# A hybrid decoder block on eight cores: one instruction block, an order from forward and backward passes, first index heads and state sums on GpSimd, and one write of the unselected marks brought over by transfers

## The chip, the cores and the metric

The kernel runs on 8 cores of one Trainium2 chip. Each core computes one of the 8 batch rows, with no traffic between cores. The metric is device time of the slowest core in microseconds (us); the number compared is the median over the runs. A core has TensorE (PE) for matmuls, VectorE (DVE), ScalarE (ACT) and GpSimd (POOL) for elementwise work, and SyncE (SP), which here only issues transfers.

## The reference, cut to what matters

```python
h = _rms(x, norm1_g)
u, q, k, v, qi, ki, wi, gates = split(h @ w_in)
y_ssm = _s5_branch(u)             # complex diagonal scan over 2048 positions, 32 groups x 64 states, gelu, gate
q, k, ki = rms per head
# per block of 128 queries:
rel    = relu(einsum('bqhd,bsd->bqhs', qi, ki))          # 4 index heads
iscore = einsum('bqhs,bqh->bqs', rel, wi * w_scale)      # -inf where key > query
idx    = top_k(iscore, 256)                              # the 256 best keys of each query
y_att  = softmax(q . k[idx] / 8) @ v[idx]                # 8 heads, one shared k and v
x = x + (sigmoid(g1) * (y_ssm @ Wps) + sigmoid(g2) * (y_att @ Wpa)) @ w_out
x = x + (silu(h2 @ Wg) * (h2 @ Wu)) @ Wd                 # h2 = rms(x), 2816 wide
```

One core has 2048 positions, 16 query tiles of 128. Tiles 0 and 1 see at most 256 keys, so they need no selection.

## The kernel before, in words

**Two parts.** `phase_front` loads x, normalizes it, computes u, q, k, v and the index vectors for all 16 tiles, and builds the tables of the state-space branch. Then `phase_main` does all else. Each part is a `with nc.Block()` of its own, so all five engines end the first before any starts the second; at the end of the front SP waits for every store of q, qi and normalized x and for the second copy of the keys.

**The state-space branch (S5)** comes first in the main part. Per step n of 8: `stm` (PE) makes the inputs of the states, `r1` (DVE, two multiplies out of PSUM, L1750 and L1751), `r2` (two sums of 256 columns, L1757 and L1758), `scn` (two scans, L1764), and `bk` (two multiplies L1775, L1776 and two sums L1780, L1781, which write the states). All of r1 to bk are on DVE. Two sets of buffers (`pbuf`) alternate, so r1 of n waits for bk of n-2. Then `ym`, `gx`, `ys`, `ye`, `gl`, `gs` (PE and ACT, L1464 to L1490) and 16 gated outputs `yo` (DVE, L1789).

**Selection.** Query tiles 2 to 15 form 7 pairs k = 0 to 6. For each tile and each chunk of up to 512 keys, `ix` (PE, L1405) makes two index heads at once, `re` (ACT, L1574) applies relu into `RR`, and `ad` (DVE) weighs and sums: L1738 multiplies the first head, L1741 and L1742 add the others. `mk` (L1794) adds the causal mask on the diagonal tile. Then a search of 32 steps finds each query's threshold bit by bit: `cD` on DVE (L1805) counts keys of the pair's even tile, `cA` on ACT (L1586) those of the odd tile, and `up` on POOL (L1941 to L1946, four ops on 2 columns) makes the next candidate for both. Each step needs the one before. `gt` and `fx` end the search, `sg` (ACT), `e1` and `e2` (DVE, a scan over the ties, L1827) settle ties, and `eq` (L1836) marks unselected keys: one op per half of the rows, as the marks go to rows 64 to 127 of one key tile `UK` and to rows 0 to 63 of the other, beside the keys. So the score matmul adds -30000 to an unselected key by itself (`MQ` holds the constant rows, set at L1712 at the start of the main part).

**Attention** of a tile: per key tile `sh` and `s` (PE, L1416, L1420), `eh` and `ex` (ACT, exp, L1599, L1603), `pv` (PE, L1431); then `oh` (DVE), `ot` (PE), `ya` (ACT, L1611).

**The dense part** works in 4 blocks of 512 positions: gates and projections `m0` to `m3` (PE, L1507; block b waits for ya of tile 4b+3 at its first m2), `ma` (POOL, L1923), `op` (L1518), norm, `g` and `u` (L1538), `dn` (L1552). Weights are converted to bf16 by transfers that POOL issues (`cv`) and come in through SP.

**The order.** `make_plan` lists every step with an engine, an assumed duration, what it waits for and a priority; `Planner.run` walks forward in assumed time and takes, among the steps that can start within 0.25 us, the one of least priority. Each engine then executes its list strictly in that order. All engines' queues are in order, SP's as well: a waiting transfer holds back those behind it.

## Time and profile before

| what | value |
|---|---|
| median of 3 runs (lowest, highest) | 1405.53 us (1400.9, 1410.84) |
| the profiled execution | 1400.27 us |
| its span, slowest core (core 5) | 1398.6 us |
| spans of the 8 cores | 1381.8 to 1398.6 us |
| granted TensorE clock, core 5 | 0.875 |
| busy PE, DVE, ACT, POOL | 1096.8, 939.6, 819.4, 311.6 us |

The profile is of one execution. Busy time of an engine is time in which an instruction executed; waits, branches and the issue of transfers don't count. Times in the views are counted from the span's start. "L12" is line 12 of the kernel before. The granted clock is the share of TensorE's full 2.4 GHz.

### The profile page before, as it was taken

What the parts mean: (1) busy time and instruction counts of PE and PEld (TensorE: products, weight loads), DVE (VectorE), ACT (ScalarE), POOL (GpSimd) and SP (SyncE); (2) the same over time, 40 slices, a digit from 0 to 9 for tenths busy, and PEclk for the clock granted to TensorE, in tenths of its full rate; (3) what the DMA queues carried; (4) which work ended last, traced back from release to release, by engine and by line L of the source; (5) the groups of instructions that cost most, each with busy time, mean ns of one, the idle gap of its engine ahead of it and who ended that gap; (6) DMA issues with size and microseconds to landing.
All of it is one profiled execution on the core that took longest, in us unless ns stands there. A gap on an engine that the chain in (4) does not pass through costs nothing.

```text
span 1398.6 us, 24175 instructions; the slowest of 8 cores (1381.8 to 1398.6 us)
## 1 busy us (share of the span) xinstructions
PE 1096.8 (78%) x6632; PEld 516.7 (37%) x6632; DVE 939.6 (67%) x1487; ACT 819.4 (59%) x1372; POOL 311.6 (22%) x1088
## 2 busy tenths in 40 slices
PE   0688662248759789987588798986979999797999
PEld 0345331114323334433233444432434444333444
DVE  5799655783758879887988699879867881123111
ACT  4656342346757677658986876877887635313110
POOL 0001000453226432223462131225211100010000
PEclk9999975556859889998698899999979999998999
DMA  6955647545948942433142142345313445442411
GB/s 144 246 124 84 95 94 113 97 95 86 168 132 203 213 131 101 173 131 129 40 173 70 59 155 91 106 157 182 140 61 120 154 130 207 187 187 90 144 53 60
DMA packets 54322, 179.22 MB, mean 128 GB/s; under 512 B 9696, under 2 KB 24288, under 8 KB 43616
## 3 DMA queue, kind: packets, MB, share of 16 engines
q1 hardware_dynamic: 43824, 147.80, 32.2%
q0 software_dynamic: 8736, 29.24, 14.2%
q8 instruction: 57, 0.93, 0.3%
q10 hardware_dynamic: 1632, 0.65, 0.2%
q14 instruction: 73, 0.60, 0.1%
HBM read 188.49 MB, written 42.99 MB: 166 GB/s over the span
## 4 chain that ended last, share of the span: by engine, by line
PE 53%; issue 8%; DVE 8%; ACT 7%; POOL 3%; DMA 3%; SPq 0%; POOLq 0%; ACTq 0%; DVEq 0%
PE psall L1538 20%; PE psall L1552 10%; PE psall L1507 8%; PE psall L1518 4%; ACT arena L1586 3%; PE psall L1431 2%; DVE arena L1805 2%; PE psall L1416 2%; PE psall L1420 2%; DMA arena<-qi_scratch 1%; DVE arena L1836 1%; DMA arena<-q_scratch 1%; DVE arena L1827 1%; PE psall L1490 1%; PE psall L1405 1%
## 5 line engine op out<-in xcount | busy, mean ns | idle before, releaser
L1586 ACT ACTIVATE arena<-arena 128x1792 uint8<-128x1792 f32 (+6 forms) x224 | 303.7, 1356 | 81.8 <-POOL arena L1943 76.7
L1805 DVE TENSOR_SCALAR_CACHE_REDUCE arena<-arena 128x384 uint8<-128x384 f32 (+6 forms) x224 | 312.9, 1406 | 48.4 <-POOL arena L1943 45.0
L1538 PE MATMUL psall<-arena 128*128 128x512 bf16 x1408 | 321.9, 386 | 6.6 <-ACT arena L1662 6.4
L1538 PEld LDWEIGHTS psall<-arena 128*128 128x128 bf16 x1408 | 137.8, 99 | 174.7 <-issue 20.1
L1507 PE MATMUL psall<-arena 128*128 128x512 bf16 x768 | 179.6, 390 | 13.7 <-DVE arena L1859 10.2
L1552 PE MATMUL psall<-arena 128*128 128x512 bf16 x704 | 164.1, 386 | 4.4 <-DVE arena L1891 4.4
L1941 POOL TENSOR_SCALAR arena<-arena 128x2 int32<-128x2 f32 x210 | 54.9, 262 | 426.5 <-DVE arena L1805 242.5
L1891 DVE TENSOR_TENSOR arena<-arena,psall 128x512 bf16<-128x512 f32 x88 | 60.2, 687 | 82.6 <-PE psall L1538 76.7
L1507 PEld LDWEIGHTS psall<-arena 128*128 128x128 bf16 x768 | 74.7, 100 | 110.0 <-issue 30.1
L1599 ACT ACTIVATE arena<-psall 128x512 bf16<-128x512 f32 x136 | 81.1, 596 | 52.7 <-PE psall L1416 50.8
L1552 PEld LDWEIGHTS psall<-arena 128*128 128x128 bf16 x704 | 68.1, 99 | 89.7 <-issue 15.2
L1603 ACT ACTIVATE arena<-psall 128x512 bf16<-128x512 f32 x136 | 80.8, 594 | 33.3 <-PE psall L1420 31.9
L1574 ACT ACTIVATE arena<-psall 128x1024 f32<-128x1024 f32 (+3 forms) x76 | 69.2, 911 | 49.2 <-PE psall L1405 44.5
L1431 PE MATMUL psall<-arena 128*128 128x65 bf16 x1088 | 59.7, 201 | 30.3 <-ACT arena L1603 30.2
L1431 PEld LDWEIGHTS psall<-arena 128*128 128x128 bf16 x1088 | 52.2, 103 | 71.6 <-issue 54.2
L1416 PE MATMUL psall<-arena 128*128 128x512 bf16 x136 | 56.1, 413 | 28.0 <-DVE arena L1836 14.7
L1859 DVE SCALAR_TENSOR_TENSOR arena<-arena,psall 128x512 f32<-128x512 f32 x64 | 43.5, 685 | 49.3 <-PE psall L1507 34.8
L1923 POOL TENSOR_TENSOR arena<-arena 128x512 bf16<-128x512 f32 x32 | 40.7, 1271 | 144.3 <-DVE arena L1859 141.6
L1518 PE MATMUL psall<-arena 128*128 128x512 bf16 x256 | 65.1, 413 | 6.5 <-POOL arena L1923 6.5
L1420 PE MATMUL psall<-arena 128*128 128x512 bf16 x136 | 56.1, 413 | 12.6 <-ACT arena L1574 12.4
L1942 POOL TENSOR_TENSOR arena<-arena 128x2 int32<-128x2 int32 x210 | 58.2, 277 | 31.8 <-POOL arena L1941 1.0
L1640 ACT ACTIVATE arena<-psall 128x512 f32<-128x512 f32 x64 | 37.8, 591 | 45.6 <-PE psall L1507 42.9
(247 smaller groups left out, 1593.8 us busy)
## 6 DMA issues: line engine op xcount, KB each, us to landing
arena<-wgu_scratch SPq DMA_DIRECT2D x44, 1024.0 KB, 5.4
arena<-wm_scratch SPq DMA_DIRECT2D x32, 768.0 KB, 7.0
arena<-x SPq DMA_DIRECT2D x32, 512.0 KB, 6.6
arena<-wd_scratch SPq DMA_DIRECT2D x16, 1024.0 KB, 6.3
arena<-wo_scratch SPq DMA_DIRECT2D x8, 1024.0 KB, 6.0
y<-arena SPq DMA_DIRECT2D x32, 256.0 KB, 2.3
arena<-wd_scratch SPq DMA_DIRECT2D x8, 768.0 KB, 5.5
wgu_scratch<-w_ffn_gate POOLq DMA_DIRECT2D x5, 1024.0 KB, 14.0
```

What stands on the lines that cost most here:

```text
L1416: e.matmul(ps[P.ring_idx[st] % 2], lhsT=UK[qt % 2][0][:, tsl(kt)], rhs=MQ[qt % 2][:, 0, :], start=True, stop=True).then_inc(s_mm.sem, s_mm ...
L1420: e.matmul(ps[P.ring_idx[st] % 2], lhsT=UK[qt % 2][1][:, tsl(kt)], rhs=MQ[qt % 2][:, 1, :], start=True, stop=True).then_inc(s_mm.sem, s_mm ...
L1431: i = e.matmul(ps[2 + h // 4][:, (h % 4) * 65:(h % 4) * 65 + 65], lhsT=pt[:, tsl(h)], rhs=vaug[:, kt, :], start=False, stop=(kt == qt), sk ...
L1507: i = e.matmul(bank(st), lhsT=w[:, o0 + 128 * kc:o0 + 128 * kc + 128], rhs=src[:, kc, :], start=(kc == 0), stop=(kc == n - 1))
L1518: i = e.matmul(bank(st), lhsT=MG[:, kc, tsl(t)], rhs=w[:, kc, :], start=(kc == 0), stop=(kc == 7))
L1538: i = e.matmul(bank(st), lhsT=w[:, kc, :], rhs=XB[:, kc, :], start=(kc == 0), stop=(kc == 7))
L1552: i = e.matmul(bank(("dn", b, nh, t, 0)), lhsT=HT[:, fc, tsl(t)], rhs=w[:, j, :], start=(fc == 0), stop=(fc == NFC - 1))
L1574: e.activation(out=RR[P.ring_idx[st] % 2][:, :, 0:w], in_=psall[:, 0:1024].rearrange("p (a b) -> p a b", a=2)[:, :, 0:w], func=AF.Relu).th ...
L1586: e.activation(out=jk[:, 0:width(qt)], in_=isc[qt], func=AF.Sign, bias=bias, accum_out=CNT[:, k, 1:2]).then_inc(ca.sem, ca.up((k, j)))
L1599: e.activation(out=half(st, 0), in_=bank8(("sh", qt, kt)), func=AF.Exp, scale=0.125).then_inc(ex.sem, ex.up(("h", qt, kt)))
L1603: e.activation(out=half(("eh", qt, kt), 1), in_=bank8(("s", qt, kt)), func=AF.Exp, scale=0.125).then_inc(ex.sem, ex.up((qt, kt)))
L1805: e.tensor_scalar(out=jk[:, 0:width(qt)], in0=isc[qt], scalar1=thr, scalar2=float(KSEL - width(PAIR[k][1])), op0=ALU.is_ge, op1=ALU.add, a ...
```

## The change

- **One block.** The two parts' functions are called one after the other in one `nc.Block`. What the block's end had guaranteed is now waited for one by one (`Seam`): for example PE waits for the q and k evictions of tile 15 before its first index matmul, DVE's r1 of n = 1 waits for four stores of index queries and the table copies. The front's ring of index queries `QI` has 4 buffers in place of 2. The `MQ` constants become a step `mq` inside the order.
- **Order.** `Planner.run(4)`: after the forward walk, a backward walk ranks each step by how late it may start, a forward walk with these ranks follows, four times; the order whose assumed end is earliest is used. Engines, durations and lines of steps stay the planner's own numbers. The front's order does not change.
- **GpSimd takes work from DVE:** the first head's multiply becomes step `aw` (38 of them), the causal mask `mk` (14), the sums `r2` and the last two sums of `bk` (16 and 16 ops). DVE keeps `bp`, the two multiplies of bk.
- **Unselected marks:** for pairs 0 to 5, `eq` is one op over 128 rows, in place of the signs, and a new SP step `dm` brings the two halves of rows to the two key tiles by two transfers. It waits for the marks and for the last score matmul of tile qt-2. Attention of the tile waits for the transfers. Pair 6 stays as before.

```diff
-            add("DVE", "ad", ("ad", qt, c0, hp), (0.72 + 2.0e-3 * w) if hp else (0.62 + 1.6e-3 * w), [("re", qt, c0, hp)], prio=0.4 if k == 0 else 1)
+            if hp == 0:
+                add("POOL", "aw", ("aw", qt, c0), 0.2 + 0.95e-3 * w, [("re", qt, c0, 0)], prio=0.4 if k == 0 else 1)
+            add("DVE", "ad", ("ad", qt, c0, hp), (0.72 + 2.0e-3 * w) if hp else (0.36 + 1.0e-3 * w), [("re", qt, c0, hp) if hp else ("aw", qt, c0)], prio=0.4 if k == 0 else 1)
...
-        add("DVE", "s5", ("r2", n), 0.8, [], prio=0.6)
-        add("DVE", "s5", ("scn", n), 1.25, [], prio=0.6)
-        add("DVE", "s5", ("bk", n), 2.0, [], prio=0.6)
+        add("POOL", "s5", ("r2", n), 1.5, [("r1", n)], prio=0.4)
+        add("DVE", "s5b", ("scn", n), 1.25, [("r2", n)], prio=0.5)
+        add("DVE", "s5b", ("bp", n), 1.4, [("scn", n)], prio=0.5)
+        add("POOL", "s5b", ("bk", n), 1.5, [("bp", n)], prio=0.4)
...
-    return P.run()
+    return P.run(4)
...
+                    e.wait_ge(tie.sem, tie.at(("e2", k, g)))
+                    if k < NP - 1:
+                        e.scalar_tensor_tensor(out=SGN[qt], in0=CUM[:, 0:width(qt)], scalar=RS[:, k, g:g + 1], in1=SGN[qt], op0=ALU.is_gt, op1=ALU.is_gt).then_inc(u_ok.sem, u_ok.up(qt))
...
+                elif kind == "dm":
+                    qt = st[1]
+                    e.wait_ge(u_ok.sem, u_ok.at(qt))
+                    e.wait_ge(s_mm.sem, s_mm.at((qt - 2, qt - 2)))
+                    for h in range(2):
+                        rows = slice(64 * h, 64 * h + 64)
+                        e.dma_start(out=UK[qt % 2][h][rows, 0:width(qt)], in_=SGN[qt][rows]).then_inc(u_in[qt % 2].sem, 16)
...
+    def dve(e):
+        dve_front(e)
+        dve_main(e)
```

**Order, place 1: DVE at the start of the S5 steps.** Before (L1750, L1751 are r1, L1757, L1758 r2, L1764 the scans, L1738 and L1742 index sums, L1775 to L1781 bk):

```order
L1750 TENSOR_TENSOR arena<-psall,arena 128x512
L1751 TENSOR_TENSOR arena<-psall,arena 128x512
L1757 TENSOR_TENSOR arena<-arena 128x256
L1758 TENSOR_TENSOR arena<-arena 128x256
L1764 SCALAR_TENSOR_TENSOR arena<-arena 128x256 x2
L1738 TENSOR_SCALAR arena<-arena 128x384
L1742 SCALAR_TENSOR_TENSOR arena<-arena 128x384
L1775 TENSOR_TENSOR arena<-arena 128x512
L1776 TENSOR_TENSOR arena<-arena 128x512
L1780 TENSOR_TENSOR arena<-arena 128x2x128
L1781 TENSOR_TENSOR arena<-arena 128x2x128
```

and in the changed kernel (L1836, L1837 are r1, L1843 the scans, L1820 and L1821 index sums, L1854 and L1855 bp, L1875 the count cD):

```order
L1836 TENSOR_TENSOR arena<-psall,arena 128x512
L1837 TENSOR_TENSOR arena<-psall,arena 128x512
L1836 TENSOR_TENSOR arena<-psall,arena 128x512
L1837 TENSOR_TENSOR arena<-psall,arena 128x512
L1843 SCALAR_TENSOR_TENSOR arena<-arena 128x256 x2
L1821 SCALAR_TENSOR_TENSOR arena<-arena 128x384
L1820 SCALAR_TENSOR_TENSOR arena<-arena 128x384
L1821 SCALAR_TENSOR_TENSOR arena<-arena 128x384
L1854 TENSOR_TENSOR arena<-arena 128x512
L1855 TENSOR_TENSOR arena<-arena 128x512
L1821 SCALAR_TENSOR_TENSOR arena<-arena 128x512
L1875 TENSOR_SCALAR arena<-arena 128x384
```

r1 of two steps now stands together, the sums are gone, and the first index sum stands behind the first scan as before.

**Order, place 2: POOL at the same place.** Before (L653 are the weight conversions, from L1930 the first search update):

```order
L653 DMA wgu_scratch<-w_ffn_gate 256x2048
L653 DMA wgu_scratch<-w_ffn_up 256x2048
L1930 TENSOR_SCALAR arena<-arena 128x2
L1931 TENSOR_SCALAR arena<-arena 128x2
L1932 TENSOR_SCALAR arena<-arena 128x2
```

and in the changed kernel (L2003, L2004 are r2, L2030 the first head's multiply aw, L2035 the mask mk, L2012, L2013 bk):

```order
L714 DMA wgu_scratch<-w_ffn_gate 256x2048
L2003 TENSOR_TENSOR arena<-arena 128x256
L2004 TENSOR_TENSOR arena<-arena 128x256
L2030 TENSOR_SCALAR arena<-arena 128x384
L2003 TENSOR_TENSOR arena<-arena 128x256
L2004 TENSOR_TENSOR arena<-arena 128x256
L2035 TENSOR_TENSOR arena<-arena 128x128
L2030 TENSOR_SCALAR arena<-arena 128x512
L2012 TENSOR_TENSOR arena<-arena 128x2x128
L2013 TENSOR_TENSOR arena<-arena 128x2x128
L2035 TENSOR_TENSOR arena<-arena 128x128
L714 DMA wgu_scratch<-w_ffn_up 256x2048
```

The sums of the states now stand on POOL in one queue with the multiplies, which wait for ACT, and with the search updates.

**Order, place 3: DVE up to the first product of block 0.** Before (L1789 x16 are the gated outputs yo, L1836 the marks of tile 3, L1805 the counts of search 1, L1859 the product):

```order
L1805 TENSOR_SCALAR arena<-arena 128x640
L1846 RECIPROCAL arena<-psall 128x8
L1849 TENSOR_TENSOR arena<-psall,arena 128x4x64 x2
L1805 TENSOR_SCALAR arena<-arena 128x640
L1789 SCALAR_TENSOR_TENSOR arena<-arena 128x512 x16
L1836 SCALAR_TENSOR_TENSOR arena<-arena 64x512 x2
L1846 RECIPROCAL arena<-psall 128x8
L1849 TENSOR_TENSOR arena<-psall,arena 128x4x64 x2
L1859 SCALAR_TENSOR_TENSOR arena<-arena,psall 128x512
```

and in the changed kernel (L1863 yo, L1875 counts of search 1, L1907 the marks of tile 3 over 128 rows, L1923 and L1926 the end of an attention tile):

```order
L1907 SCALAR_TENSOR_TENSOR arena<-arena 128x512
L1875 TENSOR_SCALAR arena<-arena 128x640
L1923 RECIPROCAL arena<-psall 128x8
L1926 TENSOR_TENSOR arena<-psall,arena 128x4x64 x2
L1875 TENSOR_SCALAR arena<-arena 128x640
L1863 SCALAR_TENSOR_TENSOR arena<-arena 128x512 x2
L1875 TENSOR_SCALAR arena<-arena 128x640
L1863 SCALAR_TENSOR_TENSOR arena<-arena 128x512 x2
L1875 TENSOR_SCALAR arena<-arena 128x640 x2
```

The marks of tile 3 no longer stand behind 16 gated outputs, and the later gated outputs alternate with counts of search 1.

## Rows read from the trace of the kernel before

**Rows 1.** Windows; busy of PE, PEld, DVE, ACT, POOL, then PEclk, DMA share, GB/s.
```profile
228.00:302.00 74.00, 21.22 (x197) 11.30 (x192) 58.65 (x132) 23.77 (x49) 30.26 (x130) 0.50 0.65 107
302.00:414.00 112.00, 79.56 (x651) 39.22 (x652) 65.37 (x130) 73.79 (x137) 30.89 (x108) 0.67 0.67 125
...
500.00:640.00 140.00, 133.64 (x729) 59.66 (x727) 118.20 (x189) 97.21 (x159) 41.10 (x171) 0.99 0.37 130
640.00:700.00 60.00, 35.15 (x186) 13.87 (x187) 53.19 (x82) 54.21 (x81) 20.88 (x86) 0.66 0.23 85
700.00:1060.00 360.00, 307.99 (x1831) 144.18 (x1830) 290.01 (x352) 279.43 (x401) 103.04 (x343) 0.92 0.34 117
1060.00:1183.00 123.00, 120.70 (x707) 56.84 (x704) 84.96 (x98) 66.92 (x95) 13.04 (x66) 1.00 0.46 155
1183.00:1399.00 216.00, 191.24 (x945) 86.52 (x941) 43.97 (x63) 47.78 (x78) 10.12 (x8) 0.94 0.35 125
```

**Rows 2.** The chain that ended last: start us, us, what.
```profile
300.37 0.74 DVE arena L1764 x2
...
355.70 13.94 PE psall L1490 x64
...
378.42 15.61 DMA arena<-q_scratch
...
413.90 5.09 PE psall L1507 x12
...
1205.65 41.43 PE psall L1507 x180
```

**Rows 3.** Timeline between the two parts: start us, us, engine, line, operation.
```profile
220.39 0.29 DVE L1167 COPY arena<-psall 128x256 bf16<-128x256 bf16 x1 [4.80 <-DMA qi_scratch<-arena]
...
221.13 4.37 SPq L1254 DMA_DIRECT2D arena<-arena  x2
...
227.70 1.93 PE L1450 MATMUL psall<-arena 128*64 128x128 bf16 x32 [12.80 <-PEq L1269]
...
235.70 0.40 DVE L1738 TENSOR_SCALAR arena<-arena 128x384 f32<-128x384 f32 x1
```

**Rows 4.** Groups of DVE by line, busy us and mean ns of one.
```profile
L1836 DVE SCALAR_TENSOR_TENSOR arena<-arena 64x384 bf16<-64x384 uint16 (+13 forms) x28 | 41.5, 1481 | 4.1 <-PE psall L1420 2.3 <-DVE arena L1828 0.4
...
L1738 DVE TENSOR_SCALAR arena<-arena 128x512 f32<-128x512 f32 (+3 forms) x38 | 18.3, 482 | 16.2 <-ACT arena L1574 15.6 <-DVE arena L1849 0.4
...
L1794 DVE TENSOR_TENSOR arena<-arena 128x128 f32<-128x128 f32 x14 | 4.1, 292 | 1.4
L1780 DVE TENSOR_TENSOR arena<-arena 128x256 bf16<-128x256 f32 x8 | 3.4, 428 | 0.9 <-DVE arena L1776 0.2
```

**Rows 5.** The nearest groups of POOL to what it takes over.
```profile
L1923 POOL TENSOR_TENSOR arena<-arena 128x512 bf16<-128x512 f32 x32 | 40.7, 1271 | 144.3 <-DVE arena L1859 141.6 <-POOL arena L1946 2.4 <-DVE arena L1805 0.2
...
L1215 POOL COPY arena<-arena 128x2048 f32<-128x2048 f32 x1 | 1.9, 1902 | 0.0
```

**Rows 6.** Timeline of DVE and POOL over one step of search 0.
```profile
261.13 0.43 POOL L1941 TENSOR_SCALAR arena<-arena 128x2 int32<-128x2 f32 x1 [0.79 <-ACT arena L1586]
261.59 1.27 DVE L1764 TENSOR_TENSOR_SCAN arena<-arena 128x256 f32<-128x256 f32 x2
261.70 0.57 POOL L1942 TENSOR_TENSOR arena<-arena 128x2 int32<-128x2 int32 x1
...
263.00 0.20 POOL L1946 TENSOR_TENSOR arena<-arena 128x2 int32<-128x2 int32 x1
...
263.97 0.36 POOL L1941 TENSOR_SCALAR arena<-arena 128x2 int32<-128x2 f32 x1 [0.78 <-ACT arena L1586]
```

**Rows 7.** DMA issues: KB each, median us from issue to landing.
```profile
arena<-q_scratch SPq DMA_DIRECT2D x32, 64.0 KB, 3.3
...
arena<-arena SPq DMA_DIRECT2D x9, 64.0 KB, 6.1
```

**Rows 8.** Waits from 500 to 1183 us: total us, times, longest.
```profile
PE psall L1416 <- DVE arena L1836: 14.7, 4, 6.9
```

More of the change, by code:

```diff
@@ L168, in run @@
+    def run(self, passes=0):
+        rank = {s: i[3] for s, i in self.info.items()}
+        ends = [(self.forward(rank), 0, rank)]
+        for n in range(passes):
+            rank = self.backward()
+            ends.append((self.forward(rank), n + 1, rank))
+        self.forward(min(ends, key=lambda e: e[:2])[2])
         return self
 MM = 0.217
-def apart_of(p, step):
-    return p.info[step][6]
 def plan_front():
@@ L675, in phase_front @@
         kk = [LO.take([128, 8, 64], BF16) for _ in range(2)]
-        QI = [LO.take([128, 2, 128], BF16) for _ in range(2)]
+        QI_LO = [LO.take([128, 2, 128], BF16) for _ in range(2)]
         sqb = [S2.take([128, 512], F32) for _ in range(2)]
@@ L685, in phase_front @@
         IOPI = S2.take([128, 33], I32)
-        QT = [S2.take([128, 2, 256], BF16) for _ in range(2)]
+        qh = [S2.take([128, 8, 64], BF16)]
+        QI = [S2.take([128, 2, 128], BF16) for _ in range(2)] + QI_LO
         rsq = S2.take([128, NT, 10], F32)
@@ L692, in phase_front @@
         junk2 = S2.take([128, 64], BF16)
-        qh = [LO.take([128, 8, 64], BF16) for _ in range(2)]
+        QT = [S2.take([128, 2, 256], BF16) for _ in range(2)]
+        qh += [LO.take([128, 8, 64], BF16)]
+        assert LO.cur == F0 + 104448
         ssq = S4.take([128, NT, 10], F32)
@@ L1313, in phase_main @@
         u_ok = sig("m_unsel")
+        u_in = [sig("m_unsel_in%d" % i) for i in range(2)]
         oh_ok = sig("m_oh")
@@ L1555, in act @@
         def act(e):
-            e.wait_ge(k_ok.sem, k_ok.at("all"))
+            e.wait_ge(front.kv_mm.sem, front.kv_mm.at(15))
+            for b in range(3):
+                e.wait_ge(blk_io[b].sem, 16)
             dumps = []
             def dump_free():
+                if not dumps:
+                    e.wait_ge(k_ok.sem, k_ok.at("all"))
                 if len(dumps) >= 2:
@@ L1689, in dve @@
         def dve(e):
-            e.wait_ge(k_ok.sem, k_ok.at("all"))
+            e.wait_ge(front.kv_mm.sem, front.kv_mm.at(15))
+            for b in range(4):
+                e.wait_ge(blk_io[b].sem, 16)
+            e.wait_ge(front.tables.sem, front.tables.at("rot"))
             dumps = []
             def dump_free():
+                if not dumps:
+                    e.wait_ge(k_ok.sem, k_ok.at("all"))
                 if len(dumps) >= 2:
@@ L1747, in dve @@
                     e.wait_ge(st_mm.sem, st_mm.at(n))
+                    if n == 0:
+                        e.wait_ge(front.q_tr.sem, front.q_tr.at(15))
+                        e.wait_ge(front.rho.sem, front.rho.at("rho0"))
+                    if n == 1:
+                        e.wait_ge(front.m0_in.sem, 128)
+                        for b in range(2):
+                            e.wait_ge(front.qi_out[b].sem, 64)
                     if n >= 2:
@@ L1825, in dve @@
                     n = width(qt)
+                    if (k, g) == (0, 0):
+                        for b in range(2):
+                            e.wait_ge(front.q_out[b].sem, 128)
                     e.wait_ge(tie.sem, tie.at(("e1", k, g)))
```

287 lines of the change are left out of this document (196 added, 91 removed).

## The prediction

> **What bounds the kernel now.** I read the windows first, then the chain of waits, then the timeline where the chain stops being TensorE's, then the groups of DVE and POOL. The windows [rows 1] show three kinds of stretch. From 228 to 302 us, PE is busy for 21.2 of 74 us and DVE for 58.7: the S5 steps and search 0 share DVE. From 302 to 414 us PE has 79.6 of 112 us, at a granted clock of 0.67. From 500 us on PE has most of the time: 133.6 of 140, 308.0 of 360, 120.7 of 123. The exception is 640 to 700 us, with 35.2 of 60 at clock 0.66, where DVE (53.2) and ACT (54.2) are both nearly full. So the end is set by PE's work plus PE's idle time, and idle time is what can be saved. After 500 us and up to 1183 us it is 6.4 + 24.8 + 52.0 + 2.3 = 85.5 us. After 1183 us only block 3 is left (216 us, PE busy 191); its products after ya of tile 15 start at 1205.65 [rows 2], and nothing of the change lies behind that point. I count no gain there.
>
> The chain [rows 2] shows where the early stretch hangs: the last scan of S5 (starts 300.37), the gate matmuls (355.70, 13.94 us), then 15.61 us of waiting for a q transfer from 378.42, then block 0's first product with attention at 413.90. Everything later is behind that last row, so I price the early part by how much earlier that row comes.
>
> **One block.** PE's first S5 matmul starts at 227.70 after an idle time of 12.80 us that the block's end made; DVE's last copy of the front waited 4.80 us for a store of index queries, and SP's last issue began at 221.13 and took 4.37 us [rows 3]. With four buffers the 4.80 us goes, and r1 of steps 0 and 1 can follow the front at once. What is late next is the index query load: the first index sum stands on DVE behind the first scan as before (place 1 of the order), needs the multiply on POOL, and that needs PE, ACT and a load that SP issues only behind its whole front queue, at about 221 us in place of 227.7. So I take 7 us from the seam (0 if the load lands late among the conversions, 12.8 if PE's whole idle time counts).
>
> **Work taken from DVE.** First heads 18.3, bk's sums 2 x 3.4, r2's two ops of the same size 2 x 3.4, mask 4.1; the marks cost 41.5 for all pairs, pairs 0 to 5 have 102 of the 133 parts of 128 columns, so 31.8, of which one of two ops goes: 15.9 [rows 4]. Sum 51.9 us of DVE's 939.6. About 20 us of it lies in S5 and pairs 0 and 1, the rest, some 32 us, after 414 us.
>
> **What POOL pays.** No row shows these ops on POOL. The nearest are 1271 ns for a sum of 512 columns and 1902 ns for a copy of 2048 [rows 5]. A sum of 256 columns is then about 0.7 us (bounds 0.64 and 1.27), 32 of them 22 us. The first heads are 133 x 128 = 17024 columns: 16 us at the copy's 0.93 ns a column, 42 at the sum's 2.5; they have one tensor input like the copy, so I take 20. With the masks POOL gets about 47 us (42 to 75) on top of 311.6. Its share is small; its queue and what it shares with DVE are what matter.
>
> **What DVE and POOL share.** In the timeline [rows 6] a POOL op on 2 columns takes 0.20 us, but 0.57 us when it meets DVE's scan, which reads two tensors from SBUF: it ends just as the first of the two scans does, and the next POOL op is held by the second. One search step there takes 263.97 - 261.13 = 2.84 us. I read it as one waiting for the other for the whole instruction. r2 and bk's sums on POOL, and scn and bp on DVE, are all of that kind; r1 (one input in PSUM) and the count (one input) are not. The step then costs, in series, 1.4 (r2) + 1.27 (scans, rows 6) + 1.37 (bp) + 1.4 (bk) = 5.4 us, plus the search updates; the old one cost 2 x 0.42 + 2 x 0.42 + 1.27 + 2 x 1.37 = 5.7 on DVE alone, plus its counts. The Trainium skill, "SBUF — State Buffer", section "SBUF: two separate sides", says the same against this change: a DVE op with two SBUF inputs and a GpSimd op that reads SBUF exclude each other for the whole instruction. The trace agrees with it (0.57 us against 0.20). If they did run beside each other, DVE's part would be 4.0 us a step; that is the basis of a rival below.
>
> **The S5 stretch.** Before, from the first index op on DVE (235.70) [rows 3] to the last scan's end (301) [rows 2] it takes 66 us. In the new order DVE has 10 counts of search 0 in this stretch in place of 21. Serial work of the 7 remaining steps: 7 x 5.4 = 38; index sums 4; multiplies and masks on POOL 3; ten updates of about 0.8 us on POOL, 8: 53, and 2 for hand-overs, 55 us. From 235.7 - 7 = 228 this ends at 283 in place of 301, 18 us earlier. Bounds: 45 us with free overlap (28 earlier), 70 if each hand-over costs more (3 earlier).
>
> **From there to block 0.** From the scan's end to the end of the gate matmuls took 370 - 301 = 69 us before, PE-bound at a low clock; I keep 66 (three index chunks moved), so 349. Search 0 has 21 steps left at 2.6 to 2.84 us, 57 us: 340, then ties and marks, 346. Before it ended at about the same time, so search 0 gives nothing, and it isn't late either. The marks of tile 3 no longer stand behind 16 gated outputs (place 3). Attention 0 to 3 with the index chunks between took 413.9 - 370 = 44 us, of which 15.6 was the q transfer [rows 2]. The q load of tile 2 now stands ahead of the first store of S5 outputs, but those of tile 3 and the marks' transfers stand behind it. I take half of the wait as saved, 8. So 349 + 44 - 8 = 385 in place of 414: 28 us with rounding (7 of it the seam's). Bounds 5 and 45.
>
> **After block 0 has started.** DVE loses 32 us of work in a stretch in which PE stands idle 85.5 us; only where DVE is what is waited for does that help, and in 640 to 700 us ACT is as full. I take a third, 11. The order: at block 0's first product search 1 has had 16 of its counts, where it had 3 (place 3). So attention 4 to 7, which wait for searches 1 and 2, come earlier against the dense work that fills PE. The idle 24.8 us of 640 to 700 and the slow clock there are what this can take; I take 10 (0 to 30). Against that stand the marks' transfers: the score matmul waited directly for L1836 in 4 places, 14.7 us [rows 8], and now a transfer lies between: 3.3 to 6.1 us by the nearest issues [rows 7], less the 1.5 us of the half op that goes. Where attention isn't waited for it costs nothing. Four to six times 1.5 to 3: -10, bounds 0 and -40, since a waiting mark also holds SP's weight loads behind it. Together +11.
>
> **Sum.** 28 + 11 = 39, rounded up by 3 for 38 first-head steps that no longer hold counts back: 42 us. 1400.27 (1398.6 and 1.7 around it) - 42 = 1358.3. The profiled run lay 5.3 below the median of 1405.53; a median should come at about 1363.
>
> **The rivals.**
> (a) GpSimd and DVE overlap, and the order pays in full. S5 ends 28 us earlier, block 0 starts 38 earlier, and 32 of the 85.5 idle us go: 1405 - 70 = 1335. For it: the idle time is there. Against: rows 6.
> (b) The early gain is swallowed. Block 0 starts early, but attention 4 to 15 come when searches 1 to 6 end, and these hang on ACT's counts, from which nothing is taken (54.2 of 60 us full). Only the seam remains: 1405 - 7 = 1398. For it: search 0 does not end earlier by my own count. Against: search 1 is 13 counts further.
> (c) Slower: POOL's queue. Each of 38 multiplies waits in it for an index matmul and a relu, with the updates of two searches behind it; DVE's own wait there was 16.2 us at 38 places [rows 4], 0.4 each. If the planner's places are wrong by 1.5 us each and the op takes 0.65, searches get 38 x 2.15 = 82 us longer. Less 28 and 11 from the other parts, and 14 for places where PE has other work meanwhile: 1405 + 29 = 1434. It decides from a mean hold of about 53 / 38 = 1.4 us. Against: the multiply stood in DVE's queue before, where it held counts just the same.
> (d) The change doesn't do what it says: the order is picked by assumed durations (POOL and DVE in parallel), and real waits take its place. That is (b) in time.
>
> **How the numbers follow.** Forecast 0.50, (a) 0.20, (b) with (d) 0.18, (c) 0.12. Faster by over 1% (below 1391.5; 1% is about what a measurement of this kernel tells from no change): the forecast, (a) and a little of (b), 0.73. Within 1%: most of (b) and the weak end of (c), 0.15. Slower: 0.12. The range must reach (a)'s 1335 partly and (b)'s 1398 fully: 1326 to 1404.
>
> **What would show it.** Right: PE's first S5 matmul near 215 to 220; scans next to r2 and bk without overlap, either side stretched; last scan near 283; block 0's first product with attention near 385; the last block as long as before, 212 us. DVE busy near 888, POOL near 359 or more. Wrong: PE idle behind POOL's multiply with updates late (c); the same 413 at block 0 (b); POOL sums of 0.7 us beside scans of 0.64 us each (a).

## The result, and the profile after

The changed kernel takes 1399.4 us in the median of all its runs, where the kernel before, run beside it, takes 1404.9. Every ratio, and every time from here on, is taken from fast runs alone, those in which neither half of the chip was held at a lower clock than the other: the ratio is then 0.9956, 95% interval 0.9941 to 0.9972, and the changed kernel's median 1398.2 us. The sign is the forecast's; of its 42 us some 6 came. The value is that of rival (b), but by luck: as shown below, neither its reason nor the 7 us that it grants to the seam came.

The windows of the profiled execution, whose span is 1398.0 us, with the columns of [rows 1] and one stretch more, the 13 us at the seam of the two parts:

```profile
215.00:228.00 13.00, 0.00 (x0) 0.00 (x0) 0.00 (x0) 0.00 (x0) 0.00 (x0) 0.50 0.98 116
228.00:302.00 74.00, 22.68 (x187) 11.37 (x187) 50.20 (x81) 19.53 (x38) 50.19 (x92) 0.50 0.53 75
302.00:414.00 112.00, 82.97 (x633) 39.39 (x632) 59.43 (x128) 78.30 (x156) 53.32 (x166) 0.67 0.71 108
...
500.00:640.00 140.00, 112.15 (x592) 50.51 (x590) 117.28 (x184) 104.94 (x165) 61.56 (x188) 0.89 0.46 124
640.00:700.00 60.00, 51.46 (x308) 23.04 (x306) 52.19 (x76) 52.63 (x78) 30.19 (x99) 0.98 0.52 171
700.00:1060.00 360.00, 310.95 (x1893) 146.85 (x1894) 283.29 (x343) 289.93 (x414) 133.69 (x360) 0.94 0.38 126
1060.00:1183.00 123.00, 118.91 (x716) 56.66 (x715) 69.89 (x83) 56.38 (x90) 6.80 (x34) 1.00 0.43 147
```

Three things stand in it. At the seam no engine does anything while the DMA engines are 98% busy. From 228 to 302 us POOL has 50.2 us where it had 30.3 [rows 1], as much as DVE. And PE's idle time from 500 to 1183 us is 27.9 + 8.5 + 49.1 + 4.1 = 89.5 us, against 85.5 before: it only moved, out of 640 to 700 us (24.8 to 8.5) into 500 to 640 us (6.4 to 27.9). Half of the latter is one wait. PE waits for block 0's normalization (L1954), which stands on DVE behind the tie scans of search 1 and counts of later searches:

```profile
522.69 1.01 PE L1602 MATMUL psall<-arena 128*128 128x128 bf16 x8 [13.80 <-DVE arena L1954]
```

The chain that ended last, in the columns of [rows 2]:

```profile
210.55 26.80 DMA arena<-qi_scratch
244.09 1.99 POOL arena L2030
...
391.45 2.98 PE psall L1583 x8
413.90 1.58 POOL arena L2030
...
1206.00 40.71 PE psall L1583 x180
```

The load of index queries, issued at 210.55, is waited for for 26.8 us, and behind it stands POOL's first head (L2030). The products after tile 15 start at 1206.00, as before (1205.65 in [rows 2]): whatever was won or lost early is gone by then but for what the spans differ by, 0.6 us.

The timeline of the seam, in the columns of [rows 3] (L714 is a conversion's issue, L1980 that of the load of w_glu, which POOL issues too, L2103 the issue of the index query load, L1524 the first S5 matmul, L1470 the first index matmul, L1654 the relu, L1821 the first index sum):

```profile
207.09 0.49 POOL L714 DMA_DIRECT2D wo_scratch<-w_out  x1 [7.09 <-DVE arena L1220]
207.48 1.93 PE L1524 MATMUL psall<-arena 128*64 128x128 bf16 x32
207.59 0.58 POOL L1980 DMA_DIRECT2D arena<-w_glu  x1
209.99 0.56 POOL L714 DMA_DIRECT2D wgu_scratch<-w_ffn_gate  x1 [0.52 <-POOL arena L1993]
210.55 1.67 SPq L2103 DMA_DIRECT2D arena<-qi_scratch  x2
...
237.48 0.50 PE L1470 MATMUL psall<-arena 64*128 64x384 bf16 x2 [28.07 <-DMA arena<-qi_scratch]
239.08 1.26 POOL L2030 TENSOR_SCALAR arena<-arena 128x384 f32<-128x384 f32 x1 [27.10 <-ACT arena L1654]
240.44 1.01 DVE L1821 SCALAR_TENSOR_TENSOR arena<-arena 128x384 f32<-128x384 f32 x1 [25.52 <-POOL arena L2030]
```

The S5 matmul does start 20.2 us earlier (207.48 for 227.70). But POOL's transfers start as early: the front's last conversion at 207.09, the load of w_glu at 207.59 and the next conversion at 209.99. The small load, issued 0.56 us after the last of these, becomes usable 27 us later. DVE idles 25.5 us, and its first index operation comes at 240.44 for 235.70 [rows 3]: the seam is 4.7 us later, not 7 earlier.

The groups that answer to [rows 4, 5]:

```profile
L1821 DVE SCALAR_TENSOR_TENSOR arena<-arena 128x512 f32<-128x512 f32 (+3 forms) x76 | 55.9, 735 | 55.2 <-POOL arena L2030 50.4 <-DVE arena L1820 0.5 <-DVE arena L1926 0.3
L2030 POOL TENSOR_SCALAR arena<-arena 128x512 f32<-128x512 f32 (+3 forms) x38 | 55.7, 1466 | 62.5 <-ACT arena L1654 55.6 <-POOL arena L2065 3.7 <-DVE arena L1936 2.3
L1907 DVE SCALAR_TENSOR_TENSOR arena<-arena 128x384 bf16<-128x384 uint16 (+11 forms) x12 | 16.2, 1347 | 0.3
L1843 DVE TENSOR_TENSOR_SCAN arena<-arena 128x256 f32<-128x256 f32 x16 | 14.7, 957 | 2.4 <-POOL arena L2004 2.4
L2004 POOL TENSOR_TENSOR arena<-arena 128x256 f32<-128x256 f32 x8 | 7.3, 915 | 0.0
L2013 POOL TENSOR_TENSOR arena<-arena 128x256 bf16<-128x256 f32 x8 | 7.1, 884 | 0.0
L1913 DVE SCALAR_TENSOR_TENSOR arena<-arena 64x1920 bf16<-64x1920 uint16 (+1 forms) x4 | 9.1, 2278 | 0.0
```

The first head takes 1466 ns on POOL, where the same operation took 482 on DVE [rows 4]: three times as long. By form it is plain that most of this is the price of a column and not of the start:

```profile
L2030 POOL TENSOR_SCALAR arena<-arena 128x512 f32<-128x512 f32 x28 | 44.9, 1605 | 22.9 <-ACT arena L1654 17.7 <-DVE arena L1936 2.3 <-POOL arena L2065 2.0
...
L2030 POOL TENSOR_SCALAR arena<-arena 128x256 f32<-128x256 f32 x3 | 3.0, 1011 | 3.4 <-ACT arena L1654 3.2 <-POOL arena L2065 0.2
```

From 256 to 512 columns it grows by 594 ns, 2.3 a column, and the mean over all 17024 columns, starts included, is 55.7 us / 17024 = 3.3 ns. The 32 sums took 26 us in all, for the 22 forecast. POOL's busy time is 423.7 us, 112 more than before.

One step of S5 beside search 0, DVE and POOL, in the columns of [rows 6] (L1843 scans, L1854 and L1855 bp, L2012 and L2013 bk, L1875 a count, L1836 r1 of the next step):

```profile
262.80 1.57 POOL L2030 TENSOR_SCALAR arena<-arena 128x512 f32<-128x512 f32 x1 [0.24 <-POOL arena L2065]
...
262.95 1.66 DVE L1843 TENSOR_TENSOR_SCAN arena<-arena 128x256 f32<-128x256 f32 x2
264.35 0.79 POOL L2012 TENSOR_TENSOR arena<-arena 128x256 bf16<-128x256 f32 x1
264.72 0.96 DVE L1854 TENSOR_TENSOR arena<-arena 128x512 f32<-128x512 f32 x1
265.10 1.17 POOL L2013 TENSOR_TENSOR arena<-arena 128x256 bf16<-128x256 f32 x1
265.60 1.21 DVE L1855 TENSOR_TENSOR arena<-arena 128x512 f32<-128x512 f32 x1
...
268.29 0.69 DVE L1836 TENSOR_TENSOR arena<-psall,arena 128x512 f32<-128x512 f32 x1
```

The two engines take turns at POOL's sums: where one meets a DVE operation with two SBUF inputs, one of the two waits (scans 957 ns in the mean for 679 before, the second multiply of bp 848 for 684, the sum L2013 1.17 us here). Beside the head it is another matter: the two scans took 1.66 us together, 0.4 more than the 1.27 they take alone, though they overlap nearly all of the head's 1.57 us. From the scans to the next step's r1 it takes 268.29 - 262.95 = 5.34 us. That stretch is not yet a step, as it holds a count but neither r1 nor r2; from the second to the last pair of scans, six steps (249.22 to 290.31), a step takes 6.8 us with all that stands between, where the kernel before took 7.5 (247.89 to 300.37, seven steps).

### The profile page after: what moved, and what is told of

Same layout as the page of the kernel before. It is cut to its first block, busy times and chain, and to the rows that moved or that the text cites. A ratio compares the mean times of both kernels' runs of the same rounds, so it can differ in the third digit from the quotient of the medians.

```text
span 1398.0 us, 24280 instructions; the slowest of 8 cores (1388.6 to 1398.0 us)
## 1 busy us (share of the span) xinstructions
PE 1089.5 (78%) x6632; PEld 515.4 (37%) x6632; DVE 900.9 (64%) x1391; ACT 817.5 (58%) x1372; POOL 423.7 (30%) x1172
## 4 chain that ended last, share of the span: by engine, by line
PE 51%; issue 14%; POOL 11%; DVE 10%; ACT 6%; DMA 5%; SPq 2%; POOLq 1%; DVEq 0%; ACTq 0%
PE psall L1614 19%; PE psall L1628 8%; PE psall L1583 8%; PE psall L1594 2%; POOL arena L2060 2%; DMA arena<-qi_scratch 2%; PE psall L1505 2%; POOL arena L2061 2%; PE psall L1491 2%; DVE arena L1875 2%; PE psall L1487 2%; POOL arena L2062 1%; ACT arena L1666 1%; SPq L1324 1%; PE psall L879 1%
## 5 line engine op out<-in xcount | busy, mean ns | idle before, releaser
L1666 ACT ACTIVATE arena<-arena 128x1280 uint8<-128x1280 f32 (+6 forms) x224 | 304.1, 1358 | 124.7 <-POOL arena L2062 107.3
L1875 DVE TENSOR_SCALAR_CACHE_REDUCE arena<-arena 128x384 uint8<-128x384 f32 (+6 forms) x224 | 313.2, 1407 | 94.2 <-POOL arena L2062 82.4
L1614 PE MATMUL psall<-arena 128*128 128x512 bf16 x1408 | 321.3, 384 | 6.3 <-ACT arena L1742 5.7
L1583 PE MATMUL psall<-arena 128*128 128x512 bf16 x768 | 191.4, 404 | 26.8 <-DVE arena L1936 20.7
L1614 PEld LDWEIGHTS psall<-arena 128*128 128x128 bf16 x1408 | 136.8, 99 | 171.8 <-issue 18.0
L1628 PE MATMUL psall<-arena 128*128 128x512 bf16 x704 | 160.0, 379 | 3.5 <-DVE arena L1968 3.5
L2060 POOL TENSOR_SCALAR arena<-arena 128x2 int32<-128x2 f32 x210 | 67.0, 319 | 254.9 <-DVE arena L1875 134.1
L1583 PEld LDWEIGHTS psall<-arena 128*128 128x128 bf16 x768 | 76.2, 102 | 127.7 <-issue 55.1
L1628 PEld LDWEIGHTS psall<-arena 128*128 128x128 bf16 x704 | 67.5, 98 | 82.6 <-issue 6.2
L1654 ACT ACTIVATE arena<-psall 128x1024 f32<-128x1024 f32 (+3 forms) x76 | 69.1, 910 | 49.0 <-PE psall L1470 43.4
L1821 DVE SCALAR_TENSOR_TENSOR arena<-arena 128x512 f32<-128x512 f32 (+3 forms) x76 | 55.9, 735 | 55.2 <-POOL arena L2030 50.4
L1470 PE MATMUL psall<-arena 64*128 64x512 bf16 (+3 forms) x152 | 33.0, 419 | 70.0 <-ACT arena L1654 36.7
L2061 POOL TENSOR_TENSOR arena<-arena 128x2 int32<-128x2 int32 x210 | 68.7, 327 | 31.7 <-POOL arena L2060 0.9
L2030 POOL TENSOR_SCALAR arena<-arena 128x512 f32<-128x512 f32 (+3 forms) x38 | 55.7, 1466 | 62.5 <-ACT arena L1654 55.6
L1972 DVE SCALAR_TENSOR_TENSOR arena<-psall,arena 128x512 f32<-128x512 f32 x32 | 21.7, 688 | 77.8 <-PE psall L1628 77.6
L1594 PE MATMUL psall<-arena 128*128 128x512 bf16 x256 | 60.2, 393 | 12.4 <-POOL arena L2042 12.3
L1491 PE MATMUL psall<-arena 128*128 128x512 bf16 x136 | 53.6, 394 | 19.8 <-ACT arena L1683 14.1
```

The lines of the kernel that those rows point to most:

```text
L1491: e.matmul(ps[P.ring_idx[st] % 2], lhsT=UK[qt % 2][1][:, tsl(kt)], rhs=MQ[qt % 2][:, 1, :], start=True, stop=True).then_inc(s_mm.sem, s_mm ...
L1583: i = e.matmul(bank(st), lhsT=w[:, o0 + 128 * kc:o0 + 128 * kc + 128], rhs=src[:, kc, :], start=(kc == 0), stop=(kc == n - 1))
L1594: i = e.matmul(bank(st), lhsT=MG[:, kc, tsl(t)], rhs=w[:, kc, :], start=(kc == 0), stop=(kc == 7))
L1614: i = e.matmul(bank(st), lhsT=w[:, kc, :], rhs=XB[:, kc, :], start=(kc == 0), stop=(kc == 7))
L1628: i = e.matmul(bank(("dn", b, nh, t, 0)), lhsT=HT[:, fc, tsl(t)], rhs=w[:, j, :], start=(fc == 0), stop=(fc == NFC - 1))
L1654: e.activation(out=RR[P.ring_idx[st] % 2][:, :, 0:w], in_=psall[:, 0:1024].rearrange("p (a b) -> p a b", a=2)[:, :, 0:w], func=AF.Relu).th ...
```

## The experiments

Each run stands beside runs of the kernel before on the same chip; a ratio is to that one, and the changed kernel's own is 0.9956. Chips differ by some 4 us, so runs of two chips are compared by their ratios. The times are medians of three to eight runs; where there were only two, both are given. A planner's line decides what engine a step is on and its assumed time; the code of the step moves with it.

| run | what differs from the changed kernel | us | ratio (95%) |
|---|---|---|---|
| e1 | no passes | 1434.5 | 1.0209 (1.0180 to 1.0238) |
| e2 | heads and masks on DVE | 1389.5 and 1392.3 | none |
| e3 | state sums on DVE | 1404.8 | 1.0008 (0.9988 to 1.0028) |
| e4 | conversions wait for the index query loads | 1388.5 | 0.9882 (0.9852 to 0.9912) |
| e5 | marks by DVE, no transfers | 1403.6 | 0.9968 (0.9945 to 0.9991) |
| e6 | two blocks | 1386.8 | 0.9862 (0.9840 to 0.9884) |
| e7 | planner told the head's true price | 1386.8 | 0.9897 (0.9849 to 0.9945) |
| e8 | the kernel before with the passes alone | 1399.9 | 0.9942 (0.9919 to 0.9965) |
| e9 | e2 and e4 | 1374.0 | 0.9760 (0.9731 to 0.9790) |
| e10 | e9 and e5 | 1386.5 | 0.9865 (0.9838 to 0.9893) |
| e11 | of the change only the one block is left | 1427.6 | 1.0177 (1.0130 to 1.0223) |
| e12 | e2 and e6 | 1381.0 and 1386.3 | none |
| e13 | e11 in two blocks, same order | 1415.8 | 1.0082 (1.0050 to 1.0114) |
| e14 | e7 and e4 | 1381.5 and 1382.9 | 0.9846 (0.9806 to 0.9886) |

**The seam.** e4 holds the conversions of the second part back until the first two index query loads have landed:

```diff
-            e.dma_start(out=Wglu, in_=w_glu).then_inc(wglu_in.sem, 16)
+                    if st[1] == N_CONV_A:
+                        for b in range(2):
+                            e.wait_ge(qi_in[b].sem, 16)
+                        e.dma_start(out=Wglu, in_=w_glu).then_inc(wglu_in.sem, 16)
```

> The load of w_glu and the first weight conversion of the main part wait until the index queries of tiles 2 and 3 have landed. Theory L: the load lands near 220 instead of 236, the last scan ends near 278 instead of 292, and the whole is 10 to 16 us faster, 1383 to 1390. Theory P: the load lands early too, but the searches and POOL take it back: 1393 to 1400.

In its timeline the index query load, the index matmul that waits for it, and the load of w_glu, behind which the conversions now stand:

```profile
219.79 1.00 SPq L2112 DMA_DIRECT2D arena<-qi_scratch  x2
222.54 0.51 PE L1470 MATMUL psall<-arena 64*128 64x384 bf16 x2 [12.06 <-DMA arena<-qi_scratch]
223.13 0.57 POOL L2041 DMA_DIRECT2D arena<-w_glu  x1 [13.23 <-DMA arena<-qi_scratch]
```

The load is usable 2.8 us after its issue in place of 27. It is also issued 9.2 us later (219.79 for 210.55), as SP's copies of keys ahead of it took 8.9 us to issue, with the front's last conversion still under way. In sum the index matmul comes 15 us earlier (222.54 for 237.48). The wait has a price: it stands in POOL's queue ahead of the first r2, so the first scan comes at 225.79 in place of 213.66. The next two query loads, issued at 224.80 behind a conversion, are late again (PE waits 10.0 us for them, up to 242.31), but DVE was nearly full then, and what that costs is not shown. Of the 15 us 12 are left at the last scan, which ends at 280.4 (292.5), and 10 at block 0's first product with attention, 401.0 (411.1), at the end of block 0's dense work, 679.9 (689.4), and in the time (1388.5 for 1398.2). So what is won before block 0 is not swallowed later; it just was not won.

That it is the transfers ahead of the load which count is borne out by e10, below, which has the same wait. There the load was issued at 207.57 with only the front's last conversion ahead (203.80), and was usable after 10.9 us.

e6 puts the two blocks back and leaves the rest:

```diff
-    with nc.Block() as block:
-        block.tensor(pe)
+    with nc.Block() as block:
+        block.tensor(pe_front)
...
+    with nc.Block() as block:
+        block.tensor(pe_main)
```

> The changed kernel with the two parts in two blocks again; the single waits, the four buffers and the order stay. Theory L (the one block's early start only ran into the late index query load): all of the early gain was lost anyway, so it costs 0 to 5 us: 1397 to 1405. Rival: the single block is worth its 12 us or more: 1410 to 1415.

It is faster by as much as e4, which neither theory had. Its timeline says why:

```profile
221.67 0.81 SPq L2109 DMA_DIRECT2D arena<-qi_scratch  x2
222.10 0.57 POOL L2022 DMA_DIRECT2D arena<-w_glu  x1 [13.56 <-POOLq L2187]
...
222.31 1.93 PE L1524 MATMUL psall<-arena 128*64 128x128 bf16 x32 [13.93 <-PEq L2187]
...
224.99 0.50 PE L1470 MATMUL psall<-arena 64*128 64x384 bf16 x2 [0.75 <-DMA arena<-qi_scratch]
```

The end of a block makes PE idle for 13.9 us, but it also makes POOL wait, and the load is issued 0.4 us ahead of the load of w_glu in place of 3 us behind it. It is usable 3.3 us later. The kernel before had this shelter too. e12 asks whether the block's end and e4's wait are the same thing:

> Two blocks again and the heads and the mask on DVE; the conversions start where the second block begins. Theory A, the end of the first block and a wait of the conversions for the query load do the same thing (they hold the conversions behind the load): the time is that of the kernel with one block, heads on DVE and late conversions, 1375 to 1382. Theory B, the one block has a gain of its own once the load is protected, since DVE and TensorE cross the seam without stopping: this one is 7 to 14 us slower than that, 1384 to 1392.

Its two times, 1381.0 and 1386.3, lie above e9's (1370.3 to 1377.5, below), which ran on a chip whose kernel before was 3 us slower. In the profiled runs, though, cores 0 to 3 have the same median span in both, 1371.4 us; only cores 4 to 7 differ (1379.3 at a granted clock of 0.877, 1368.7 at 0.891). The run does not settle a difference of 10 us between them.

e11 undoes everything but the block with its single waits and its ring of four (the edits of e2, e3, e5 and e1 together), and e13 is that kernel in two blocks:

> The changed kernel with every other part undone (heads, r2 and block sums, mask and marks on DVE, no passes), so that against the kernel before only the one block is left. Theory A, the joined block lets the conversions of weights run ahead of the small load of index queries and so costs time by itself, as the run with two blocks showed: 1410 to 1418 against 1405 before (ratio 1.004 to 1.009). Theory B, the one block costs only in the changed kernel, where GpSimd's queue is also full of heads: 1398 to 1404, up to 7 us faster than before.

> The kernel of the run with the one block only, in the very same order of instructions on every engine, but in two blocks. Theory A, the joined block costs by itself (the load of index queries stands behind the conversions; that kernel's first index matmul came at 244.6 us instead of 231.4): this one is 10 to 25 us faster than 1424.8 to 1436.5, so 1403 to 1415. Theory B, that kernel's loss is in its order, which no pass refined and which differs from the order of the kernel before although the work is the same: the second block brings under 5 us, 1420 to 1430.

e11 lost 1.8%, more than either theory had. Its load was issued at 209.02 and its index matmul ran at 244.59 after 37.02 us of waiting. With the very same order of instructions, e13 is 13 us faster (ratios 1.0177 and 1.0082), its load usable 3.2 us after the issue. So the one block by itself costs about 13 us there, and 13 us (0.9956 to 0.9862) in the changed kernel by e6. What is left in e13, an unrefined order of the work of the kernel before, with the single waits and the ring of four, costs another 0.8%.

**GpSimd's first head.** e2 puts it back on DVE, with the mask:

```diff
-                add("POOL", "aw", ("aw", qt, c0), 0.2 + 0.95e-3 * w, [("re", qt, c0, 0)], prio=0.4 if k == 0 else 1)
+                add("DVE", "ad", ("aw", qt, c0), 0.26 + 0.6e-3 * w, [("re", qt, c0, 0)], prio=0.4 if k == 0 else 1)
```

> The first head's multiply and the mask go back to DVE (38 ops of 1.47 us leave POOL, about 0.48 us each come back to DVE); all else is as in the changed kernel. Theory P: DVE no longer waits 50 us for the multiply and the search updates are not held behind it: 1375 to 1388 us. Theory L: the early stall stays and decides: 1395 to 1402. Theory O: any change of the order moves it by up to 10 us either way.

e9 adds e4's wait:

> Both e2's and e4's edits on the changed kernel: first heads and masks on DVE, w_glu and the first conversion held until the index queries have landed. If the two losses are separate (theory: each is a stretch of the chain of its own): 1399 - 10 - 10.5 = about 1379, 1375 to 1383. If they stand for the same wait (the early stall hides the multiply's cost or the other way): 1387 to 1390.

e2's two times are 6 to 9 us under the changed kernel's 1398.2, between the ranges of theories P and L, and that with a seam no better (index matmul at 243.47). e9 is the fastest kernel of the study, 2.4% under the kernel before: the two losses add up, as the theory of separate losses had it (1374.0, a shade under its 1375). Its group of heads, on DVE:

```profile
L2010 DVE TENSOR_SCALAR arena<-arena 128x512 f32<-128x512 f32 (+3 forms) x38 | 18.5, 487 | 22.9 <-ACT arena L1654 22.5 <-DVE arena L1928 0.2
```

487 ns each, 18.5 us on the engine thought to be too full, against 55.7 us on POOL and 50.4 us of DVE waiting for it. Of the 50.4 us one wait of 25.5 is the late load's; in e4, without that one, DVE waits 23.4 us for the heads.

e7 leaves the head on POOL and tells the planner its price; e14 adds e4's wait.

```diff
-... 0.2 + 0.95e-3 * w, ...
+... 0.05 + 3.0e-3 * w, ...
```

> The changed kernel, but the planner prices GpSimd's first head at 0.05 us + 3.0 ns a column (as it was measured in the changed kernel) instead of 0.2 us + 0.95 ns. Theory A, the planner's wrong price orders work badly round an engine that it believes quicker: with the true price the order puts other work ahead of the sums, DVE waits less than 50 us for the first heads, and the time falls to 1385 to 1392 (ratio to the changed kernel 0.990 to 0.995). Theory B, the head itself on the slow engine is what costs, whatever the planner believes: 1396 to 1402, no change, and only taking the heads off GpSimd brings the 10 us.

> The heads stay on GpSimd, the planner prices them truly, and the conversions wait for the query load. Theory A, of the 12 to 18 us that the heads on DVE bring over the same kernel with heads on GpSimd, most is the order that the wrong price made: then this one equals the kernel with heads on DVE and late conversions, 1372 to 1380 (ratio to before 0.976 to 0.981). Theory B, the slow head itself costs it: 1384 to 1390 (ratio 0.985 to 0.989), as with late conversions alone or with the true price alone.

e7's median is in theory A's range, but its interval reaches from 0.985 to 0.9945; DVE's wait for the heads falls from 50.4 to 44.0 us, little. With the load protected, the true price brings nothing that can be told (e14 0.9846, e4 0.9882, intervals that overlap), while the heads on DVE do (e9 0.9760, interval clear of e14's). That is theory B of e14: heads on the slow engine cost, and not only the order made from their wrong price. The masks moved back along with the heads, and each kernel has an order of its own, so no run has the head's price by itself. In e14 the price is unchanged and DVE still waits:

```profile
L2010 POOL TENSOR_SCALAR arena<-arena 128x512 f32<-128x512 f32 (+3 forms) x38 | 57.1, 1504 | 28.9 <-ACT arena L1654 23.4 <-POOL arena L2074 5.3 <-DVE arena L1877 0.2
L1821 DVE SCALAR_TENSOR_TENSOR arena<-arena 128x512 f32<-128x512 f32 (+3 forms) x76 | 55.4, 729 | 23.1 <-POOL arena L2010 18.7
```

**The state sums.** e3 puts r2 and bk's sums back on DVE:

```diff
-        add("POOL", "s5", ("r2", n), 1.5, [("r1", n)], prio=0.4)
+        add("DVE", "s5", ("r2", n), 0.8, [("r1", n)], prio=0.6)
...
-        add("POOL", "s5b", ("bk", n), 1.5, [("bp", n)], prio=0.4)
+        add("DVE", "s5", ("bk", n), 0.8, [("bp", n)], prio=0.6)
```

> r2 and the last sums of bk go back to DVE. POOL loses 26 us of work, DVE gets 13.5. Theory P with exclusion (scan and sums can't run beside each other anyway): the S5 stretch is as long as in the changed kernel or up to 8 us shorter, time 1390 to 1400. If the sums on POOL had been worth their move: last scan 10 us later than 292, time 1405 to 1410.

It is 0.5% slower than the changed kernel, and its last scan ends at 298.8 us for 292.5: with all their stretching the sums on POOL are worth some 7 us. Its scans take 679 ns again, as before, which shows that POOL's sums are what stretched them:

```profile
L1843 DVE TENSOR_TENSOR_SCAN arena<-arena 128x256 f32<-128x256 f32 x16 | 10.2, 679 | 0.8
```

**The marks.** e5 writes them on DVE for each half of the rows and drops the transfers:

```diff
+NDM = 0
-            if k < NP - 1:
+            if k < NDM:
                 add("SP"...
```

> The marks are written by DVE into both key tiles as before (two ops over 64 rows, 24 ops in place of 12), and no transfer carries them; all else as in the changed kernel. Theory M (the transfer's latency and SP's queue cost more than DVE's 16 us): 1388 to 1396. Rival (half the op was worth it): 1401 to 1410. No difference that shows, 1397 to 1401, if neither is on the chain.

> The kernel with the heads on DVE and the late conversions, and in addition the unselected marks written by DVE for both halves of the rows, with no transfers of marks. Theory A, the marks' part is worth nothing either way, as in the run with the marks alone: 1376 to 1380. Theory B, DVE is now so much fuller (heads, mask and marks all on it) that 16 us more of DVE work reach the end in part: 1382 to 1392.

Alone, the marks' part is worth nothing that can be told: 0.9968 and 0.9956, intervals that overlap, though DVE has 16 us less. Where the heads are on DVE as well (e10 against e9), giving DVE the marks too costs 1% (0.9865 for 0.9760). That it is the relief which counts there is argued: e10 has another order as well, and with it reaches block 0's first product with attention at 394.5 us, 7 us before e9 (401.5), and loses all of that and more behind it.

**The order.** e1 takes the passes out (`P.run(4)` to `P.run(0)`), e8 gives them alone to the kernel before.

> The changed kernel with the passes taken out of the planner (one forward walk with the old priorities); engines, transfers and the one block stay. Theory P (POOL's cost is the cause: the order is good, but what stands on POOL is dear): without the passes it gets slower than the changed kernel's 1399 us, 1410 to 1430. Theory O (the order itself is the cause, because its assumed durations are off by two and more for POOL): it gets faster than 1399, 1380 to 1395. Rival L (the load of index queries behind the conversions): no difference beyond 5 us.

> The kernel before with only the planner's passes added (four, the best kept); engines, blocks and marks as before. Theory (the passes are worth what they are in the changed kernel, some 35 us between 1434 and 1399): 1370 to 1385, below the changed kernel. Rival (the passes pay only where POOL has work to place): 1398 to 1408.

The passes alone make the kernel before 0.6% faster; the theory that they are worth there what they are in the changed kernel (1370 to 1385) failed. The changed kernel without them is 2.5% slower than with them, and at 1434.5 us above even theory P's range. Unrefined orders lie 0.8 to 2.1% above the kernel before (e13, e11, e1), of which the one block makes some 0.9% in e11 and, if it costs the same there, in e1. So part of what the passes do in the changed kernel may be to win back what the new steps had lost; no run separates this. And the passes alone (0.9942) do as much as the whole change (0.9956): its other parts, some of them good for 0.5% (e3) and some of them harmful (one block, heads), add up to nothing that can be told.

## Why the prediction was wrong, step by step

- **One block: wrong in sign.** The step "I take 7 us from the seam" named the danger itself ("0 if the load lands late among the conversions") but set 0 as its bound. Measured, the first index sum came at 240.4 for the 228 forecast. In the kernel before the block's end held POOL's transfers back; that the load would be usable as soon after its issue as there could not be taken over to a kernel in which they are issued up to 3 us ahead of it. The block's end was read as a cost only; e6 and e13 show that it sheltered a load that everything waits for.
- **First heads: mis-sized.** "16 us at the copy's 0.93 ns a column, 42 at the sum's 2.5 ... so I take 20": 55.7 us came, 3.3 ns a column, outside both bounds. The number of tensor inputs, for which I chose the copy, is not what prices an operation on POOL: the head, with one, took 1605 ns for 512 columns, the sum of [rows 5], with two, 1271. Nor is it stretching alone: the fastest of the 38, with 128 columns, took 613 ns.
- **S5 and search 0: right in length.** The stretch from the first index sum to the last scan took 292.5 - 240.4 = 52 us for 55, with the 10 counts that were forecast in it. The sum of 5.4 us for r2, scans, bp and bk in series can't be checked as such, since the steps overlap (the 5.34 us above are another stretch). The exclusion read from [rows 6] holds for POOL's sums, and e3 confirms it.
- **From the scan to block 0: wrong.** 102 us was forecast (66 + 44 - 8), 118.6 was measured (292.5 to 411.1), 112.3 before. The term that failed is the 66, "from the scan's end to the end of the gate matmuls": 82.3 us (292.5 to 374.7), where the kernel before took 68.0. The 44 - 8 = 36 behind it came as 36.4, and PE's waits no longer list the q transfer. The new order of PE puts an index matmul ahead of the rest of S5, and PE stands 8.1 us before it:

```profile
294.64 0.75 DVE L1821 SCALAR_TENSOR_TENSOR arena<-arena 128x512 f32<-128x512 f32 x1
295.48 0.38 ACT L1654 ACTIVATE arena<-psall 128x256 f32<-128x256 f32 x1 [0.60 <-DVE arena L1821]
296.12 0.29 PE L1470 MATMUL psall<-arena 64*128 64x128 bf16 x2 [8.05 <-ACT arena L1654]
```

  The matmul waits for relu (L1654), and relu for the index sum L1821, as it needs the buffer which that sum reads. The sum's head had been ready for 30 us: it is the one at 262.80 in the lines of the S5 step above. So this wait was made by DVE's order, in which the sum stands behind the rest of S5, and not by the slow head. e4 has the same wait (8.0 us). Nor does a long stretch need the slow head: e9 takes 76.8 us for it where e4 takes 79.8, and e8, the kernel before with the passes alone and its heads on DVE, takes 86.9. What else fills the 82.3 us is open; PE was busy 63.8 us in it for 58.1 before, at a granted clock of 0.63 for 0.69. Of the 28 us by which block 0 was to be earlier 2.8 came: 12 were lost at the seam and 17 here, and 3 won in the S5 stretch.
- **After block 0: nothing for 11.** PE's idle time from 500 to 1183 us is 89.5 us for 85.5. DVE lost 38.7 us of work, not 51.9: the marks gave 16.2 as forecast (41.5 to 25.3), but stretched scans, bp and index sums took some 12 back ((957 - 679) x 16, (775 - 686 + 848 - 684) x 8, (735 - 695) x 76 and (753 - 691) x 38 ns are 11.8 us). The four direct waits for the marks [rows 8] are gone, but others took their place, the 13.8 us for the normalization above all; so the 10 us for the order did not come either. The marks' transfers held nothing up: none of PE's waits from 500 to 1183 us is for a transfer, so the -10 for them was as empty as the relief. (They can: in e4 PE waited 5.5 us for one, at 366.6 us.) e5 shows the two together at nothing.
- **The last block** starts where it did (1206.0 us for 1205.65 [rows 2]) and is not shorter, as forecast.
- **The rivals.** (b) gave the time, 1398, but its reason, that attention comes when ACT's counts end and so swallows an early start, fails in e4: 10.1 us earlier at block 0 are 9.8 us less at the end. Its 7 us from the seam were a loss. (c) named a wait that is there, but only half its size. DVE waits for POOL's head 20 of 38 times, 50.4 us in all; without the 25.5 us that the load made it is 24.9 us, 0.7 for each of the 38, half of the 1.4 us from which it was to decide. That updates of the searches were held back behind the heads is not shown. It took 0.65 us for the head where 1.47 was measured. In time the heads and masks were about 17 us (0.9882 to 0.9760), not 82. (a) fails by the stretched scans. (d) has something in it: told the true price (e7), the planner may have gained some 8 us, though its interval overlaps the changed kernel's.

What stays open: why the small load waits so long behind conversions (its queue is another one; the traces show only that no engine but the DMA worked); what makes the stretch before block 0 longer than before; and how much of e9's 2.4% a second block would keep.

## What to carry to other kernels

Before two blocks are joined, list the transfers that the block's end holds back, and what small load is issued beside them; if something waits for that load, give the bulk transfers a wait on it, which here was worth 10 us in four lines. Before an operation goes to GpSimd, measure that operation there, with its operands: a copy's price per column (0.93 ns) was less than a third of that of a multiply with a scalar per row (3.3 ns). A full engine is not relieved by giving an operation to one three times slower if the full one then waits for the result; and when an order is computed, compare its variants with the order redone for each, since the passes alone moved the changed kernel by 2.5%.

## What the runs showed of the hardware

- A load of two tiles of index queries became usable 2.1 to 3.3 us after its issue when it was issued after 219 us and ahead of the transfers of the second part (e4, e6, e9, e12, e13, e14), 10.9 us after its issue when the front's last conversion had been issued 3.8 us ahead of it (e10), and 23 to 36 us after its issue when transfers of the second part were ahead of it too (the changed kernel, e1, e2, e3, e5, e7, e11). In the changed kernel the DMA engines were 98% busy meanwhile and moved 116 GB/s (215 to 228 us).
- A TENSOR_SCALAR of 128x512 f32 took 1605 ns in the mean on POOL. The group of 38, of 128 to 512 columns, took 1466 ns in the mean on POOL and 482 to 487 on DVE.
- The scans of 128x256 f32 took 957 ns beside POOL's sums and 679 without them (e3). The Trainium skill, "SBUF — State Buffer", section "SBUF: two separate sides", says that a VectorE operation with two SBUF inputs and a GpSimd operation that reads SBUF exclude each other for the whole instruction. For the sums the trace agrees. Beside the head at 262.80 the trace does not show it: the two scans and the head, 1.27 and 1.57 us long alone, were over in 1.8 us (262.80 to 264.61), where turns would take 2.8.
